# Who issues the transposed reads, and the order of pair products, transposes and fills in a gated-delta-rule layer

### What does this kernel compute?

```python
def deltanet_mixer(u_lat, u_ctx, w_in, conv_w, a_log, dt_bias, o_norm_g, w_out, need_ctx):
    def branch_inputs(u):
        p = u @ w_in
        qkv = jax.nn.silu(centred_dwconv(p[..., :DN_CONV_DIM], conv_w))
        z = p[..., DN_CONV_DIM:DN_CONV_DIM + DN_VAL_DIM]
...
def chunk_gated_delta(q, k, v, g, beta, s0):      # per head and direction, chunks of 64 tokens
...
    a = jnp.where(strict, jnp.einsum('bhncd,bhnsd->bhncs', kb, kc) * decay, 0.0)
    t_inv = lax.linalg.triangular_solve(eye + a, jnp.broadcast_to(eye, a.shape),
                                        left_side=True, lower=True, unit_diagonal=True)
...
    def step(s, xs):
        v_new = u_i - jnp.einsum('bhcd,bhde->bhce', w_i, s)
        o = jnp.einsum('bhcd,bhde->bhce', qd_i, s) + jnp.einsum('bhcs,bhse->bhce', qk_i, v_new)
        s = s * gl_i[..., None, None] + jnp.einsum('bhcd,bhce->bhde', kd_i, v_new)
        return s, o
...
    def finish(o, z):
        o = rms_norm(jnp.transpose(o, (0, 2, 1, 3)), o_norm_g).astype(z.dtype)
        return (o.reshape(b, l, DN_VAL_DIM) * jax.nn.silu(z)) @ w_out
```

### Which lines change?

SP issues all eight turned reads; ScalarE's queue keeps its four plain ones. For group 0, P1 and P2 of its z go from between turn and joins into the prologue, in other banks, and the addition of P2 with them. The v transposes of group 7 go from ahead of the scan of group 6 into its first step, in banks 0 and 1. In group 7's solve, the fill goes in twos from step 6 on, the finish of group 6 stands behind step 7 (before: 2), the two mod_turn behind step 9 (before: 12), and P6 and P5 of group 7's z stand ahead of the end of solve (before: behind it).

```diff
--- before.py
+++ after.py
@@ -306,11 +306,12 @@
     yield "kn", 0
     yield from grams(0, 1)
     yield p[13]
+    z = unit(0, 2, "P1") + unit(0, 2, "P2")
     yield from (("exp", 0, 0), ("exp", 0, 1), ("gram", 0, 0), ("gram", 0, 1), *scaled(0, 0), p[14], *scaled(0, 1))
     yield from (*grams(4, 2), *conv(0, 2), p[15])
-    yield from (("exp", 0, 4), ("exp", 0, 2), ("gram", 0, 4), ("gram", 0, 2), *grams(3), *scaled(0, 4))
-    yield from (("exp", 0, 3), *scaled(0, 2), ("gram", 0, 3), *scaled(0, 3), *grams(5), ("exp", 0, 5))
-    yield from (("gram", 0, 5), *scaled(0, 5), *unit(1, 0, "P1"), *conv(0, 3))
+    yield from (("exp", 0, 4), ("exp", 0, 2), ("gram", 0, 4), ("gram", 0, 2), *grams(3), *z[:1], *scaled(0, 4))
+    yield from (("exp", 0, 3), *scaled(0, 2), ("gram", 0, 3), *z[1:3], *scaled(0, 3), *grams(5), ("exp", 0, 5))
+    yield from (*z[3:], ("gram", 0, 5), *scaled(0, 5), *unit(1, 0, "P1"), *conv(0, 3), ("pair_add", 0, 2, "P2"))
     for j in range(8):
         k = j + 1
 
@@ -362,15 +363,17 @@
             yield "pair_add", k, 1, "P3"
             yield from unit(k, 1, "P4")
 
-            yield from zh[:2] + t[2:6]
+            yield from (zh[:2] if j else []) + t[2:6]
             behind = [zh[2:3] + t[6:9], t[9:10] + [("silu", k, 0, 1)] + zh[3:5] + z_add("P2") + t[10:13],
                       zh[5:7] + t[13:15],
                       [("norm_sq", k, 0), ("norm_sq", k, 1)] + zh[7:8] + z_add("P5") + t[15:17],
                       t[17:] + [("norm", k, 0)] + zh[8:10] + z_add("P7"),
                       [("norm_x", k, 0), ("norm", k, 1)] + zh[10:12],
                       z_add("P3") + zh[12:] + [("norm_x", k, 1)], []]
+            if j == 0:
+                behind = [[x for x in more if x not in z and x != ("pair_add", 0, 2, "P2")] for more in behind]
             if k == 7:
-                behind[7] = [("silu", 7, 2, 3), ("turn", 7, 0), ("turn", 7, 1)]
+                behind[7] = [("silu", 7, 2, 3)]
         else:
 
 
@@ -385,17 +388,16 @@
             yield "zg", 6
             for i in range(1, 16):
                 yield "solve", 7, i
-                yield p[3 + i]
-                if i == 2:
+                yield from p[3 + i:4 + i] if i < 6 else p[2 * i - 3:2 * i - 1] if i < 13 else []
+                if i == 7:
                     yield "finish", 6
-                if i == 12:
+                if i == 9:
                     yield "mod_turn", 4
                     yield "mod_turn", 5
                 if i == 14:
                     yield "pair_add", 7, 2, "P2"
             yield "solved", 7
             yield "fin_y", 6
-            yield from p[19:23]
             yield "pair_add", 7, 2, "P5"
             yield from p[23:25]
             yield "pair_add", 7, 2, "P7"
@@ -435,7 +437,11 @@
                 yield "scan_u", j, s, 0
                 yield "scan_u", j, s, 1
             yield from scale[s][2:]
+            if (j, s) == (6, 0):
+                yield "turn", 7, 0
             yield "scan_o", j, s
+            if (j, s) == (6, 0):
+                yield "turn", 7, 1
             yield from after[s]
         if j < 7:
             yield "decay", k, 5
@@ -898,7 +904,9 @@
 
         PAIR_BANKS = ((7, 6, 5), (1, 0, 7), (0, 1, 4))
 
-        def pair_banks(j, p):
+        def pair_banks(j, p, name):
+            if (j, p) == (0, 2):
+                return 4, 0, 5 if name == "P2" else 1
             return (0, 1, 7) if (j, p) == (7, 2) else PAIR_BANKS[p]
 
         PAIRS = [(1, 0)]
@@ -1176,7 +1184,7 @@
                     inverses_out(*which)
                     e.wait_ge(*at("inverses_out", which[0], 3))
                     e.wait_ge(*at("clean", which[0]))
-                    for q in range(0, 8, 2):
+                    for q in range(8):
                         back_turned(e, which[0], q).then_inc(*landed("back_turned", which[0], q))
                     for q in range(0, 8, 2):
                         back(e, which[0], q).then_inc(*landed("back", which[0], q))
@@ -1357,7 +1365,7 @@
 
             def pair_product(j, p, name, part):
 
-                (a, b, c), (a_, b_) = pair_banks(j, p), pair_weights(j, p)
+                (a, b, c), (a_, b_) = pair_banks(j, p, name), pair_weights(j, p)
                 s = [quarter(S_dn, n) for n in range(4)]
                 bank, left, right, n, first, event = {
                     "P1": (a, a_[:, 0], U_H[:, 0, :, 0], None, True, "snap1"),
@@ -1393,7 +1401,7 @@
 
             def turn(j, h):
                 e.wait_ge(*at("silu", j, 2 + h))
-                b, x = 2, conv_of(j, 2 + h)
+                b, x = 0 if j == 7 else 2, conv_of(j, 2 + h)
                 take_banks(b, b + 1)
                 for c in range(6):
                     a = c * 128 + (4 if c >= 2 else 2)
@@ -1449,8 +1457,7 @@
             def join_p(size, j, g):
                 b = JOIN_BANKS[g]
                 if size == 16:
-                    e.wait_ge(*at("back_turned", j, 6))
-                    e.wait_ge(*at("back_turned_side", j, 7))
+                    e.wait_ge(*at("back_turned", j, 7))
                 else:
                     e.wait_ge(*at("inv_dve", j, g, "x", 32))
                 take_banks(b)
@@ -2208,7 +2215,7 @@
                     e.wait_ge(*at("scan_rr", 6, 5, 1))
                 elif j:
                     e.wait_ge(*at("y", j - 1))
-                copy(pair_half(j, p, place_), ps[:, pair_banks(j, p)[0], 0:HALF_PAD]).then_inc(*mark(f"pair_{event}", j, p))
+                copy(pair_half(j, p, place_), ps[:, pair_banks(j, p, name)[0], 0:HALF_PAD]).then_inc(*mark(f"pair_{event}", j, p))
 
             def silu(j, *tiles):
                 if j >= 2:
@@ -2384,8 +2391,6 @@
                     j = which[0]
                     e.wait_ge(*at("inverses_out", j, 3))
                     e.wait_ge(*at("clean", j))
-                    for q in range(1, 8, 2):
-                        back_turned(e, j, q).then_inc(*landed("back_turned_side", j, q))
                     for q in range(1, 8, 2):
                         back(e, j, q).then_inc(*landed("back_side", j, q))
                 elif what == "y":
@@ -2791,7 +2796,7 @@
 
             def pair_add(j, p, name):
 
-                _, b, c = pair_banks(j, p)
+                _, b, c = pair_banks(j, p, name)
                 place_, bank, old, new = {"P2": (11, c, "snap1", "c11"), "P5": (12, b, "snap2", "u4"),
                                           "P7": (22, b, "snap3", "c22"), "P3": (12, c, "u4", "c12")}[name]
                 x = pair_half(j, p, place_)
@@ -2832,7 +2837,7 @@
             def turn(j, h):
                 vv = vN[j % 2][:, 0:2 * T_ALL].rearrange("p (c h e) -> p c h e", c=6, h=2)
                 e.wait_ge(*at("turn_pe", j, h))
-                a = 1024
+                a = 0 if j == 7 else 1024
                 e.tensor_copy(vv[:, :, h, :], psf[:, a:a + T_ALL].rearrange("p (c e) -> p c e", c=6)).then_inc(*mark("v", j, h))
 
             def qk_of(c):
```

### What does the profiler show before the change?

The page is one execution under the profiler, slowest core; times in us unless marked ns, Lnnn a source line. Parts: engine busy times, 40 slices in busy tenths (PEclk is TensorE's granted clock), DMA queues, the critical chain, the costliest instruction groups (busy, mean ns, idle before and its releaser), DMA issues.

```text
span 2864.8 us, 37203 instructions
## 1 busy us (share of the span) xinstructions
PE 2721.9 (95%) x15106; PEld 1870.2 (65%) x15106; DVE 1490.6 (52%) x2932; ACT 932.3 (33%) x2229; POOL 375.0 (13%) x276
## 2 busy tenths in 40 slices
PE   8799999999999899999999989999999999999997
PEld 3557677677676657644644336588676673688886
DVE  4466776767767627522333434433356321777732
ACT  1426456464463622022333213222224311222200
POOL 0221120211211100000000012122123220000031
PEclk9899999999999999999999999999999999999999
DMA  5120221202202154221000112021222112221220
GB/s 228 46 46 21 68 38 38 57 21 68 57 18 57 62 169 176 72 83 59 30 30 23 39 40 79 30 89 59 78 115 87 45 74 95 82 89 73 93 84 30
DMA packets 104653, 196.69 MB, mean 69 GB/s; under 512 B 81857, under 2 KB 87617, under 8 KB 92961
## 3 DMA queue, kind: packets, MB, share of 16 engines
q1 hardware_dynamic: 69248, 189.01, 18.7%
q10 hardware_dynamic: 35232, 5.28, 1.4%
HBM read 182.73 MB, written 11.53 MB: 68 GB/s over the span
## 4 chain that ended last, share of the span: by engine, by line
PE 85%; DVE 7%; ACT 5%; issue 1%; DMA 1%; ACTq 1%; SPq 0%; DVEq 0%
PE ps L1379 11%; PE ps L1846 10%; PE ps L2046 9%; PE ps L1293 7%; PE ps L1593 6%; PE ps L2074 4%; PE ps L1863 3%; PE ps L1986 3%; PE ps L1724 2%; PE ps L1474 2%; PE ps L1459 2%; PE ps L1736 2%; PE ps L1420 2%; ACT arena L2104 1%; PE ps L1563 1%; PE ps L1551 1%
## 5 line engine op out<-in xcount | busy, mean ns | idle before, releaser
L2103 ACT ACTIVATE arena<-ps 64x128 f32<-64x128 f32 (+10 forms) x699 | 273.1, 408 | 803.1 <-PE ps L1379 200.5
L1379 PE MATMUL ps<-arena 128*128 128x385 f32 x1232 | 425.6, 496 | 16.2 <-ACT arena L2103 16.2
L1379 PEld LDWEIGHTS ps<-arena 128*128 128x128 f32 x1232 | 230.4, 192 | 169.2 <-issue 17.5
L1846 PE MATMUL ps<-arena 128*128 128x256 f32 x1456 | 327.7, 379 | 2.0 <-ACT arena L2103 2.0
L1846 PEld LDWEIGHTS ps<-arena 128*128 128x128 f32 x1456 | 270.6, 190 | 40.2 <-issue 5.7
L2046 PE MATMUL ps<-arena 128*128 128x256 f32 x1176 | 254.6, 378 | 0.0
L2046 PEld LDWEIGHTS ps<-arena 128*128 128x128 f32 x1176 | 222.1, 189 | 32.7 <-issue 0.5
L1293 PE MATMUL ps<-arena 128*128 128x512 f32 x496 | 220.6, 603 | 14.7 <-DVE arena L3138 5.1
L1293 PEld LDWEIGHTS ps<-arena 128*128 128x128 f32 x496 | 94.8, 192 | 138.9 <-issue 128.2
L2104 ACT ACTIVATE arena<-ps,arena 128x128 f32<-128x128 f32 x544 | 156.3, 380 | 76.4 <-PE ps L1527 45.9
L1593 PE MATMUL ps<-arena 128*128 128x512 f32 (+1 forms) x512 | 172.0, 491 | 0.3 <-DVE arena L2967 0.3
(11 more groups left out here) (361 smaller groups left out, 4289.4 us busy)
## 6 DMA issues: line engine op xcount, KB each, us to landing
arena<-in_ada_w SPq DMA_DIRECT2D x12, 2048.0 KB, 8.9
arena<-in_w_up SPq DMA_DIRECT2D x11, 2048.0 KB, 8.0
arena<-in_w_dil SPq DMA_DIRECT2D x9, 2048.0 KB, 7.9
arena<-in_w_dn SPq DMA_DIRECT2D x8, 2048.0 KB, 8.8
arena<-in_w_gate SPq DMA_DIRECT2D x6, 2048.0 KB, 8.3
arena<-in_w_down SPq DMA_DIRECT2D x4, 2816.0 KB, 9.5
arena<-in_att_in SPq DMA_DIRECT2D x5, 2048.0 KB, 7.9
arena<-in_w_z SPq DMA_DIRECT2D x8, 1024.0 KB, 4.8
```

The costliest lines, as they stand in the source:

```text
L1379: m = e.matmul(ps[:, bank, 0:HALF_PAD], left[:, k], right[:, k], start=first and k == 0, stop=k == 3, skip_group_check=not first)
L1846: m = e.matmul(ps[:, bank, 0:256], left[:, k], right[:, k], start=first and k == 0, stop=k == 3, skip_group_check=not first)
L2103: return e.activation(out, x, ACT.Copy)
```

### How long did it take before?

| | |
|---|---|
| time, median of 3 runs | 2869.92 us (2868.41 to 2871.49) |
| the profiled execution | 2866.64 us |
| its span | 2864.8 us |
| TensorE matmuls busy | 2721.9 us, 95% of the span |
| VectorE, ScalarE, GpSimd busy | 1490.6, 932.3, 375.0 us |
| share of TensorE in the chain that ended last | 85% |
| mean granted clock of TensorE | 0.985 of full speed |
| DMA | 196.69 MB, mean 69 GB/s |

### What was expected?

TensorE was taken to set the pace, stopping only where another engine holds it up. Terms of 7.1 + 5.0 + 5.3 + 3.5 + 4.0 = 24.9 us gave 2845 us, between 2834 and 2857; faster 0.93.

### Did it help?

About level: a run takes 0.41% less time than it did.

| | before | changed |
|---|---|---|
| median | 2871.49 us (2867.23 to 2874.17, 13 runs) | 2858.2 us (2854.51 to 2865.04, 13 runs) |
| profiled execution | 2866.64 us | 2863.85 us |
| mean granted clock there | 0.985 | 0.982 |

The ratio is 0.9959 with a 95% interval of 0.9952 to 0.9966: faster by 11.8 us (0.41% of 2871.49), with 24.9 us forecast. The 13 times of the changed kernel go with the clock that TensorE was granted: four executions with a mean of 0.986 took 2854.51 to 2857.28 us, five with 0.982 took 2861.77 to 2865.04, and the profiled one is of these five, so its trace shows more time at the lower clock than a middle execution has.

What follows compares the result with a forecast made beforehand.

Steps and rivals of the forecast that it cites:

- ScalarE is free 1.92 us sooner in each group, 7.1 us in seven waits: Pair product's waits for ScalarE's bank copy: transposed reads move to SP, so seven waits, none over 1.94 us, go: 7.1 us.
- SP's last turned read lands later, but TensorE has 5 us of pair products before the joins: Before the joins: SP's longer list lands its last transposed read later, but 5 us of pair products cover it; no cost counted.
- The prediction's strongest case against itself: Joins wait 4 us in each of eight groups for SP's last transposed read, eating the gain and ending at 2877 us.
- Group 7: 5.0 us for the snapshot and 5.3 us for the finish: Group 7's solve: earlier P6 snapshot ends P7's wait, 5.0 us; seven slices put ahead of group 6's finish save 5.3.
- Group 0's z P1 and P2 fall into stops of the prologue, 4 us: Two units of about 2.6 us fall into prologue stops of 3.05 and 4.11 us; less exposed VectorE evictions, 4 us gained.
- The v transposes of group 7 move inside the scan, 3.5 us: Last v transposes wait 3.8 us for their silu; moving them inside the scan was counted as gaining 3.5 us.

### Why was the prediction wrong?

The forecast was 24.9 us faster, to 2845 us and between 2834 and 2857, by a sum of terms for the parts of the change; the kernel got 11.8 us faster (ratio 0.9959, 0.9952 to 0.9966; median 2858.2 us), just under half. The direction was right, the size was not.

**The main cause.** The change takes away, in groups 0 and 7, the work that stood between the issue of the inverses' reads and the joins that need them, and has SP issue all eight turned reads in a row at the same time. SP needs 3.89 us for the eight where SP and ScalarE side by side had needed 1.92, so the last read lands later, and TensorE reaches the joins first. In the profiled execution it waits there 1.97 us in group 0 and 3.38 us in group 7, and then runs part of its next work at the lower clock, 1.2 GHz of 2.4 (granted 0.50 and 0.51 in group 0's slices of 5 us, 0.75 and 0.56 in group 7's): joins of 2.99 us took 5.42 and 4.66. With the reads of these two groups alone shared out again and the rest of the change kept, both waits are gone, the clock there stays at 1.00, and the kernel took 0.9921 (0.9907 to 0.9934) of the time before, 22.7 us faster. That is 10.9 of the 13.1 us that were missing from the forecast, with an interval of some 4 us.

In these traces the clock is the larger share. In group 0 the wait of 1.97 us takes the place of an old one of 1.94, which came one unit earlier, ahead of the last pair product, and the first join starts as soon after the prologue's stop as with the reads shared (39.78 and 40.07 us); behind it the way to the second set of joins takes 17.67 us against 13.34. In group 7 the join starts 21.10 us after the mod_turn, against 19.44 with the new order of group 7 alone: 1.66 us of waiting. From there to the second set of joins it takes 20.30 us, against 17.12: 3.18 us of clock.

The times of all executions point the same way. Those of the changed kernel had a mean granted clock of 0.982 (five, 2861.77 to 2865.04 us), 0.983 or 0.984 (four) or 0.986 (four, 2854.51 to 2857.28 us), about 1.8 us for each thousandth; the five with the reads of groups 0 and 7 shared had 0.986 to 0.989. The two means are 0.9838 and 0.9878, so by an estimate from these numbers about 7 of the 10.9 us go with the clock, wherever in the kernel it was lost.

The Trainium skill, TensorE: Matmul & The Clock Gate, section "HAM oscillation — how this bites in real kernels", describes a kernel whose DMA waits, of about 3 to 5 us by the page, bring the clock down, so that the next stretch of work starts cold. In group 7 the trace agrees, with a wait of 3.38 us for a DMA and 4.66 us for the joins right behind it. In group 0 it agrees in kind, with 0.50 and 0.51 in the two slices of 5 us from 195 us on, but the wait was shorter, 1.97 us, and the joins right behind it, from 191.90 us, still ran at full clock.

Step by step:

- *ScalarE is free 1.92 us sooner in each group, 7.1 us in seven waits.* Right in mechanism and, alone, in size: with SP issuing all eight turned reads and nothing else changed, the kernel was 8.0 us faster (0.9972, 0.9960 to 0.9984), and all seven waits went from its trace. In groups 1 to 6 it also held within the whole change: with the reads of groups 0 and 7 shared, having SP issue all eight in the other six was worth 7.8 us, with an interval of some 5 us.
- *SP's last turned read lands later, but TensorE has 5 us of pair products before the joins.* This is the step that failed. The 5 us are P4 and z P1, two units. In group 0 the change itself moves z P1 away. In group 7 P6 and P5 now stand before the inverses leave, and the wait of 5.0 us that had covered the reads is gone; of P7, P3 and P4 the first two are done 1.8 us after the first read is issued at 1017.94 (P4 is free to start at 1020.45), and the last read is there at 1026.69. The step was checked in the kernel before, not in the kernel that the other steps make. The prediction's strongest case against itself named just this wait, but put it in all eight groups at once, and the sum held none of it.
- *Group 7: 5.0 us for the snapshot and 5.3 us for the finish.* Both waits went. With the new order alone the kernel was 8.3 us faster (0.9971, 0.9961 to 0.9981), of 10.3 forecast, which the interval does not rule out; P4 then waited 2.51 us for its bank, which the sum had left out. With SP issuing all eight as well, that wait was 0.72 us and the 3.38 us at the joins came in its place.
- *Group 0's z P1 and P2 fall into stops of the prologue, 4 us.* Alone 4.6 us (0.9984, 0.9975 to 0.9993): right in size, but in part by luck. z P2 takes the bank of the next group's P2, which VectorE empties only behind a convolution, so one unit of eight records moved behind the stop, which grew from 4.11 to 8.40 us (9.09 in the whole change). In that part's trace the first joins start where they did, at 191.62 us against 191.73, and 3.2 us are gained only by the second set of joins, 204.57 against 207.74: of the two units moved, one was hidden. The remaining 1.4 us is within the interval.
- *The v transposes of group 7 move inside the scan, 3.5 us.* Wrong. Alone it gave nothing (0.9999, 0.9990 to 1.0008). The transposes wait for a silu on ScalarE, and the scan's own copy stands behind that silu in ScalarE's order: waits of 3.8 and 1.1 us became 1.1, 1.9, 1.1 and 0.5 us, that is 4.9 us became 4.6.

What stays open: 13.1 us were missing, 10.9 are shown as above and 3.2 are the transposes'; that their sum is over 13.1 is within the intervals. How the 10.9 us divide between group 0, group 7 and the clock is read from one execution of each kernel and was not tested; those two differ by another 9.0 us in groups 1 to 6, where the programs are alike. When the clock falls is open too. After the wait of 1.94 us ahead of group 0's last pair product, it fell in the kernel before (0.67 in the slice from 185 us; two units took 7.14 us, against 5.45 in group 3 at full clock) and with z's products moved alone (P4 took 4.49 us instead of 2.86), but not after the same wait of 1.93 us with the reads of groups 0 and 7 shared (P4 2.86 us).

### What carries over to other kernels?

Terms that are each right alone may spend the same slack twice: when one part of a change makes a transfer later and another takes away the work that covered it, lay both on one timeline before adding. A wait can cost more than its own length, through the clock of the work behind it, and not in every kernel alike: in group 0, waits of some 1.95 us were followed by 4.3 us of lost time, by 1.6 us or by none. And moving a consumer into a later slot frees nothing if its producer still stands, on its own engine, ahead of what the new slot waits for.

### What did the hardware show that was not expected?

TensorE stopped in the middle of a set of joins, with no releaser in the trace, in groups 3 and 6 of the changed kernel's profiled execution; for group 3 (520 to 566 us):

```profile
549.35 1.81 PE L1481 MATMUL ps<-arena 64*64 64x32 f32 x54
552.39 1.91 PE L1481 MATMUL ps<-arena 64*64 64x32 f32 x42 [1.23 <-issue]
554.23 3.96 PE L1387 MATMUL ps<-arena 128*128 128x385 f32 x8
```

The trace has no wait that ended there, yet 1.23 us pass between two of their matmuls, and the eight pair-product records behind take 3.96 us instead of 2.86. In the kernel before the stop stands at a like place with 0.22 us. A 2048 KB weight load had been issued at 542.45 and took 11.2 us to land. The cause of the stop was not tried. The clock in the slices of 5 us from 550 us on is 0.81 and 0.85, so the stop may have part in the changed kernel's wider scatter (10.5 us between its shortest and longest time, 6.9 before). That is not shown, as one execution alone was traced.

SP and ScalarE each need about 0.48 us for one of these reads (3.89 / 8 and 1.92 / 4), whichever issues it, and the two issue side by side. The Trainium skill, DMA: Bandwidth & Descriptors, section "Issuing engines are not separate DMA queues", says that issuing from several engines saves only the time to initiate, usually small beside the transfer. For a single read the trace agrees, with 0.48 us to issue and some 5 us from the last issue, at 1021.83, to the join at 1026.69. For eight in a row it adds up to 3.89 us against 1.92, on the way to joins that then waited 1.97 and 3.38 us.
